# Block with a product-key expert layer: 24 instead of 32 rows of keys computed densely, and gathers of values that begin at dot 64

## What was changed

Only 24 rows of keys are computed. The 24 chunks going up and 24 going down leave eight megabyte chunks out on either side; the picks in rows 24 to 31 are gathered instead. The quads begin after gather 64 and come every 3.25 dots. The places of the index products, maps, gate batches, gain and second dense products are moved to suit: the second products run with quads 31 to 54 instead of 26 to 57. Buffers behind the smaller arena move.

```diff
-DENSE = 32
+DENSE = 24
...
-EARLY = 5 * TOPK
+EARLY = 4 * TOPK
...
-    return EARLY + 3 * k
+    return EARLY + 13 * k // 4
...
-INDEX_UP = {19: 0, 26: 1}
-WEIGHT_UP = 29
-MAP_QUADS = (6, 16)
-GATE_QUAD = 9
-GAIN_QUAD = 25
-DOWN_QUAD = 26
+INDEX_UP = {12: 0, 19: 1}
+WEIGHT_UP = 22
+MAP_QUADS = (11, 21)
+GATE_QUAD = 14
+GAIN_QUAD = 30
+DOWN_QUAD = 31
...
-UP_EXP = {1: 4, 5: 5, 9: 6, 13: 7, 18: 8, 22: 9, 27: 10, 31: 11}
-UP_GELU = {3: 0, 11: 1, 20: 2, 28: 3}
-HOT_DOTS = tuple(106 + 3 * b for b in range(GB))
-LAST_JOIN_DOT = 155
-DOWN_DOTS = tuple(quad_after(DOWN_QUAD + 8 * j + 7) + 4 for j in range(3))
-INDEX_OUT = {54 + 12 * w: w for w in range(HEADS)}
-INDEX_IN = {66 + 12 * w: w for w in range(HEADS)}
+UP_EXP = {1: 4, 5: 5, 9: 6, 13: 7, 18: 8, 22: 9}
+UP_GELU = {3: 0, 11: 1, 20: 2}
+HOT_DOTS = tuple(108 + 3 * b + b // 4 for b in range(GB))
+LAST_JOIN_DOT = 160
+DOWN_DOTS = (188, 207, 227)
+INDEX_OUT = {38 + 13 * w: w for w in range(HEADS)}
+INDEX_IN = {50 + 13 * w: w for w in range(HEADS)}
...
-WEIGHTS_OUT = {max(18 + 16 * w, 68 + 12 * w): w for w in range(HEADS - 1)}
-WEIGHTS_IN = {max(21 + 16 * w, 78 + 12 * w): w for w in range(HEADS - 1)}
+WEIGHTS_OUT = {max(18 + 16 * w, 52 + 13 * w): w for w in range(HEADS - 1)}
+WEIGHTS_IN = {max(21 + 16 * w, 62 + 13 * w): w for w in range(HEADS - 1)}
...
-        v_rows = [keys_sb[:, :], mixer[:, DENSE * TOK:DENSE * TOK + D], w_ring[:, 2, :], w_ring[:, 3, :]] \
+        v_rows = [keys_sb[:, :], mixer[:, 4 * D:5 * D], w_ring[:, 2, :], w_ring[:, 3, :]] \
...
-                if k in (50, 54):
+                if k in (50, 54, 58):
                     row_weight((k + 2) // 4)
-                if k == TAIL_QUAD:
-                    row_weight(HEADS - 1)
...
-            dots_gelu(4)
-            gate_exp(12)
-            gate_exp(13)
-            dots_gelu(5)
-            gate_exp(14)
-            gate_exp(15)
-            for w in range(6, HEADS):
-                if w == 9:
+            for k in range(QUADS):
+                for n in range(quad_after(k - 1) if k else EARLY - 2, quad_after(k) if k < QUADS - 1 else GATHERS + 1):
+                    if n - 2 in SELECT_DOTS and SELECT_DOTS[n - 2] > 9:
+                        gate_exp(SELECT_DOTS[n - 2])
+                    if n % TOPK == 0 and 3 * TOPK < n <= GATHERS:
+                        dots_gelu(n // TOPK - 1)
+                if k == QUADS // 2 - 1:
+                    for q in range(4):
+                        acc_out(q)
+                if k == GAIN_QUAD:
                     for q in range(4):
                         gain_rows(q)
-                if w == 10:
-                    for q in range(4):
-                        acc_out(q)
-                dots_gelu(w)
```

More of the change, by code:

```diff
@@ L230, in build @@
         u_rows = [ada_ring[:, i, :] for i in range(4)] + halves_of(mixedT[:, :, :])
-        v_rows = [keys_sb[:, :], mixer[:, DENSE * TOK:DENSE * TOK + D], w_ring[:, 2, :], w_ring[:, 3, :]] \
+        v_rows = [keys_sb[:, :], mixer[:, 4 * D:5 * D], w_ring[:, 2, :], w_ring[:, 3, :]] \
             + halves_of(hT[:, :, :]) + halves_of(mixedT[:, :, :]) + u_rows[0:4]
-        d_rows = [mixer[:, DENSE * TOK:DENSE * TOK + D]] + [w_ring[:, i, :] for i in range(4)] \
+        d_rows = [mixer[:, 4 * D:5 * D]] + [w_ring[:, i, :] for i in range(4)] \
             + [mixer[:, i * D:(i + 1) * D] for i in (0, 1, 3)]
-        EXTRA = DENSE * TOK + D
+        EXTRA = 5 * D
         value_w = [mixer[:, EXTRA + i * 512:EXTRA + (i + 1) * 512] for i in range(2)]
-        hot1 = [mixer[:, EXTRA + 1024 + i * 256:EXTRA + 1024 + (i + 1) * 256].rearrange("p (n b) -> p n b", n=8)
+        hot1 = [mixer[:, EXTRA + 1024 + i * 8 * DENSE:EXTRA + 1024 + (i + 1) * 8 * DENSE].rearrange("p (n b) -> p n b", n=8)
                 for i in range(2)]
@@ L1654, in join @@
                 v.tensor_tensor(part_, part_,
-                                bank[DENSE_BANKS[b % 2]][:, :].rearrange("p (t b) -> p b t", t=GTOK), ALU.mult
+                                bank[DENSE_BANKS[b % 2]][:, 0:GTOK * DENSE].rearrange("p (t b) -> p b t", t=GTOK), ALU.mult
                                 ).then_inc(s_join, 1)
```

## The computation

```python
def peer_ffn(t, w_q, sub_keys, u_tab, v_tab):
    q = (tf @ w_q).reshape(T, PEER_HEADS, 2, PEER_HALF)
    s = jnp.einsum('thpd,hpnd->thpn', q, sub_keys)
    sv, si = lax.top_k(s, PEER_TOPK)
    cand_s = (sv[:, :, 0, :, None] + sv[:, :, 1, None, :]).reshape(T, PEER_HEADS, PEER_TOPK * PEER_TOPK)
    cand_i = (si[:, :, 0, :, None] * PEER_N_KEYS + si[:, :, 1, None, :]).reshape(T, PEER_HEADS, PEER_TOPK * PEER_TOPK)
    top_s, pos = lax.top_k(cand_s, PEER_TOPK)
    idx = jnp.take_along_axis(cand_i, pos, axis=-1)
    g = jax.nn.softmax(top_s, axis=-1)
    ...
        u = u_tab[ic]
        act = jax.nn.gelu(jnp.einsum('cd,chkd->chk', xc, u))
        w = gc * act
        return jnp.einsum('chk,chkd->cd', w, v_tab[ic])
```

## The kernel as it stood

| what | value |
|---|---|
| time, median of three | 1728.61 us (1723.56 to 1731.72) |
| the profiled execution's own time | 1719.41 us |
| its span | 1717.5 us |
| TensorE matmul busy | 1334.3 us (78%) |
| VectorE busy | 1195.2 us (70%) |
| GpSimd busy | 878.8 us (51%) |
| granted TensorE clock, mean | 0.883 |
| moved by DMA | 633.90 MB, mean 369 GB/s |

### One profiled run, no edit

One profiled execution on the slowest core, in us unless ns is written; L12 is line 12 of the kernel. 1 busy time (PEld: TensorE's weight loads), 2 busy tenths in 40 slices (PEclk: granted clock), 3 DMA queues, 4 the chain that ended last, 5 costly groups with the idle time before them and its releaser, 6 DMA issues.

```text
span 1717.5 us, 18722 instructions
## 1 busy us (share of the span) xinstructions
PE 1334.3 (78%) x6900; PEld 937.9 (55%) x6900; DVE 1195.2 (70%) x2071; ACT 191.7 (11%) x401; POOL 878.8 (51%) x603
## 2 busy tenths in 40 slices
PE   6878997999999999974347676667776667777766
PEld 4437786887888888861013343434443434445532
DVE  7869898876599999997768788864453444434442
ACT  2013664002111111120000000000000000000000
POOL 3401232332244544546678888875555556455652
PEclk8999998999999999996767676788998889889988
DMA  9998887899798889969899999999999999999997
GB/s 380 421 420 312 319 328 296 363 422 364 301 367 344 305 347 386 351 261 393 327 378 372 367 402 386 393 377 407 389 416 403 408 385 408 404 379 405 404 368 307
DMA packets 108084, 633.90 MB, mean 369 GB/s; under 512 B 29130, under 2 KB 29386, under 8 KB 32458
## 3 DMA queue, kind: packets, MB, share of 16 engines
q0 software_dynamic: 73728, 397.69, 58.5%
q1 hardware_dynamic: 34272, 235.09, 34.3%
HBM read 769.84 MB, written 2.10 MB: 449 GB/s over the span
## 4 chain that ended last, share of the span: by engine, by line
DMA 29%; PE 25%; DVE 17%; POOL 15%; issue 13%; ACT 1%; POOLq 0%; DVEq 0%; SPq 0%; ACTq 0%
DMA ada_ring<-in_peer_u,lru_sq 21%; PE ps L830 13%; PE ps L626 9%; DVE ada_ring L1257 6%; DMA ada_ring<-in_w_ada 5%; POOL ada_ring L567 5%; DVE ada_ring L1623 3%; POOL w_ring L589 3%; POOL hT L589 2%; POOL mixedT L589 2%; POOL keys_sb L589 2%; DMA ada_ring<-in_peer_v,sqsum 1%; POOL mixer L589 1%; DMA w_ring<-in_w_chunks 1%; PE ps L798 0%
## 5 line engine op out<-in xcount | busy, mean ns | idle before, releaser
L567 POOL DMA_INDIRECT ada_ring<-in_peer_u,lru_sq x230 | 385.0, 1674 | 362.6 <-DVE picks L1623 286.0
L1623 DVE CUSTOM_DVE_ANT_0 ada_ring<-ada_ring,first 128x2048 f32<-128x2048 f32 x128 | 290.1, 2290 | 308.1 <-DMA ada_ring<-in_peer_u,lru_sq 308.1
L927 PE MATMUL ps<-keys_sb,mixer 128*32 128x512 f32 x248 | 158.7, 801 | 158.7 <-DMA w_ring<-in_peer_v,sqsum 158.7
L1623 DVE CUSTOM_DVE_ANT_0 ada_ring<-ada_ring,silu_row 128x2048 f32<-128x2048 f32 x102 | 230.2, 2288 | 62.7 <-DMA ada_ring<-in_peer_u,lru_sq 62.7
L927 PE MATMUL ps<-hT,mixer 128*32 128x512 f32 x496 | 158.8, 799 | 145.3 <-DMA mixedT<-in_peer_v,sqsum 145.3
L1257 DVE CUSTOM_DVE_ANT_0 ada_ring<-ada_ring,silu_row 128x2048 f32<-128x2048 f32 x96 | 226.4, 2369 | 31.6 <-DMA ada_ring<-in_w_ada 30.6
L895 PE MATMUL ps<-mixer,w_ring 128*128 128x256 f32 x1024 | 229.4, 382 | 5.8 <-DVE x2T L1663 5.8
L895 PEld LDWEIGHTS ps<-mixer,w_ring 128*128 128x128 f32 x1024 | 192.0, 190 | 50.4 <-issue 18.0
L626 PE MATMUL ps<-hT,w_ring 128*128 128x256 f32 x960 | 214.8, 384 | 3.2 <-DMA w_ring<-in_w_chunks 2.4
L626 PEld LDWEIGHTS ps<-hT,w_ring 128*128 128x128 f32 x960 | 183.1, 193 | 30.2 <-DMA w_ring<-in_w_chunks 2.8
L927 PEld LDWEIGHTS ps<-hT,mixer 128*32 128x32 f32 x496 | 39.6, 141 | 244.6 <-issue 244.6
(11 more groups left out here) (262 smaller groups left out, 1697.8 us busy)
## 6 DMA issues: line engine op xcount, KB each, us to landing
ada_ring<-in_w_ada SPq DMA_DIRECT2D x96, 1024.0 KB, 9.0
w_ring<-in_dense SPq DMA_DIRECT2D x55, 1024.0 KB, 8.9
w_ring<-in_w_chunks SPq DMA_DIRECT2D x48, 1024.0 KB, 9.4
w_ring<-in_w_qkv SPq DMA_DIRECT2D x16, 640.0 KB, 11.1
mixer<-in_dense SPq DMA_DIRECT2D x9, 1024.0 KB, 9.1
ada_ring<-in_peer_u,lru_sq POOLq DMA_INDIRECT x230, 12.7
x2T<-in_xT SPq DMA_DIRECT2D x1, 2048.0 KB, 8.1
first<-in_gates SPq DMA_DIRECT2D x1, 1024.0 KB, 14.2
```

Source lines behind the costliest of these rows:

```text
L567: g.indirect_dma_start(u_rows[u_slot(n)], None, peer_u, bass.IndirectOffsetOnAxis(ap=u_idx[:, n:n + 1], axis=0), bounds_check=NKEY * NKEY ...
L927: last = mm(bank[ACC_BANKS[q]][g_ * GROUP:(g_ + 1) * GROUP, :], value_w[w % 2][:, at_:at_ + GROUP], v_rows[quad_set(k) * 4 + g_][:, q * 51 ...
L1623: v.tensor_tensor_reduce(u_rows[slot], u_rows[slot], h_token[t], 1.0, 0.0, ALU.mult, ALU.add, dots[t][:, m:m + 1]).then_inc(s_u_used, 1)
```

## A guess before measuring

TensorE, and nearly VectorE, bound the dense ups, then the DMA engines bind to the end. 90 us more against 55 us saved gives +35 us, put at +30 us after small gains: 1758 us, between 1740 and 1772.

## On the chip

Run time went up by 1.9%.

The changed kernel took 1761.68 us (median of four, 1759.91 to 1762.43), the kernel before 1726.42 us beside it: a ratio of 1.0194, with a 95% interval of 1.0173 to 1.0216. By the medians that is 35 us slower, by the ratio 33 us, and clear of the noise either way. The profiled execution took 1759.91 us, its span is 1758.1 us.

A forecast was written before the change was run, and what follows sets the result against it.

The forecast's parts named there:

- The ups end 55 us earlier, and quads can follow at once: Dense chunks going up: eight fewer at 6.92 us each save 55 us, and the quads can start that early.
- A gather grows from 0.777 to 0.845 MB: All gathers: with 24 dense rows about 19.4% of picks fall in them, not 26%, so each gather moves more.
- The long stage runs at one rate, 386 GB/s, so that it grows by 90 us: First quad to end: DMA engines limit, 404 MB instead of 369 MB, 1047 us instead of 957 us.
- 55 us are saved at the front: Before the first quad: eight fewer up chunks on TensorE save 55 us, set against 90 us more later.
- A few microseconds come back, as quads fill gaps: While the last selections run, quads fill gaps, and larger early `peer_u` gathers hide under TensorE: +35 us becomes +30 us.
- The strongest way to the other side, a pace per gather and not per byte, with 1708 us: Long stage: 448 gathers at 2.2 us cost 35 us more against 55 us saved; any faster outcome given 0.05.

## Looking back

### Why the time came out as predicted, and the reckoning behind it did not

A dot is VectorE's product with one gathered row set of `peer_u`, a quad four gathers of `peer_v` with TensorE's products, the ups the dense chunks that TensorE multiplies first. Places are the dots and quads at which quads, gates and second dense products are issued.

The main cause first. The picks in the eight rows of keys that are no longer computed have to be fetched: 33.9 MB, nearly all of it in the stage in which the DMA engines are the limit. Fetching them in the kernel before, with nothing else changed, made it 41 us slower (ratio 1.0239). In the changed kernel, leaving the same picks out made it 36 us faster, back to the time of before (ratio 0.999). So in either kernel these bytes cost about as much as was measured, and at the new places what the change saves elsewhere it loses elsewhere:

| step from the kernel before | ratio to it | step |
|---|---|---|
| the picks of eight more rows gathered | 1.0239 | +41 us |
| and 24 chunks up and down instead of 32, quads still from gather 80, every three dots | 1.0086 | -26 us |
| and the new places, with quads from gather 64, every 3.25 dots: the change | 1.0194 | +19 us |

The steps are differences of the ratios, in us of the kernel before. How far each kernel had come by 1200 us shows the same. Its DMA packets up to then, first in the kernel before, then in the changed one:

```profile
DMA packets 71283, 432.23 MB, mean 360 GB/s; under 512 B 17692, under 2 KB 17948, under 8 KB 19996
```

```profile
DMA packets 68485, 432.39 MB, mean 360 GB/s; under 512 B 14870, under 2 KB 15126, under 8 KB 17174
```

Both had moved 432 MB. Of their totals, 633.90 and 650.92 MB, 202 and 219 MB were left: 17 MB more, which at the 400 GB/s of that part are about 43 us.

The prediction was 1758 us, in a range of 1740 to 1772, and 1762 us were measured. It forecast a slower kernel for the right reason, bytes in a DMA-bound stage. Point by point:

- **The ups end 55 us earlier, and quads can follow at once: held.** It reckoned 6.92 us a chunk from TensorE's busy chain; the ups ended at 697.6 us and the first gather of values moved from 760.4 to 705.6 us. The larger gathers of `peer_u` under the ups did not hold them up, as it said.
- **A gather grows from 0.777 to 0.845 MB: held.** The queue moved 431.56 MB in 512 gathers, 0.843 MB each.
- **The long stage runs at one rate, 386 GB/s, so that it grows by 90 us: the sum held, its price for bytes did not.** From the first quad to the end the stage grew from 957 to 1052 us, by 95 us. But the rate, taken as fixed because the busy share was 0.99, was no limit. The same program with larger gathers ran at 398 instead of 383 GB/s between 860 and 1160 us, and at 405 instead of 393 from 1560 to 1700 us, and so paid 41 us for 28.6 MB where the fixed rate says 74. The other extreme is wrong as well: at 410 GB/s, the highest rate that the stage already showed for 100 us, its 369 MB and these 28.6 would take 970 us instead of 957, 13 us more. The price lay between.
- **55 us are saved at the front: true there, and gone by 1200 us.** With the gathered bytes of before, fewer chunks and the earlier start at the new places were worth nothing (1725.6 against 1728.1 us). The line of the gathers of values, in windows, shows where it went (busy us, instructions; clock, DMA share, GB/s). First the kernel before, then the changed kernel, then the kernel with the first quads three dots apart and the last weight products later:

```profile
700.00:1200.00 500.00, 190.43 (x124) 0.76 0.95 369
```

```profile
700.00:1200.00 500.00, 175.06 (x124) 0.66 0.93 368
```

```profile
700.00:1200.00 500.00, 188.54 (x136) 0.69 0.97 388
```

  By 1200 us the changed kernel has issued 124 gathers of values, no more than the kernel before, which began 55 us later, and ten gathers of `peer_u` fewer. In between its quads go out every 3.25 dots instead of every three: it ran at 376 GB/s from 860 to 1160 us, where quads three dots apart reached 405 or more. That its second products come later may add to this and was not tried by itself. What goes with the time is the bytes moved: 24 dense rows at the old places had only 120 gathers of values out by 1200 us but 435.7 MB moved, and the kernel of the last line 442.8 MB; both ended earlier than the changed kernel with its 432.4 MB.
- **A few microseconds come back, as quads fill gaps: missed, with the wrong sign.** The new places cost 19 us. Setting the distance of the first 32 quads back to three dots (3.5 behind them), with what hangs on them, took 12 us off by the ratios; moving the weight products of the last four heads one quad later then took 12 more (ratio 1.0054). With its DMA engines kept fuller, computing 24 rows costs some 9 us, not 35.
- **The strongest way to the other side, a pace per gather and not per byte, with 1708 us: half true.** Up to some 1200 us the changed kernel issues its gathers at the same pace with and without the extra bytes (134 from 860 to 1160 us in both, at 376 and 341 GB/s). By 1200 us it has then moved 17 MB less than with them (415.5 against 432.4 MB), and is three gathers of `peer_u` further. Behind that the stage is bound by bytes, and there the 35 us arise.

So two errors met: the bytes were priced 33 to 41 us too high (74 against 41 us in the kernel before, 77 against 36 in the changed one), and the shorter ups and fewer chunks were credited with about as much that the new places did not let through. That the time was hit was in part luck, and says nothing for the single terms.

The Trainium skill, in "DMA: Bandwidth & Descriptors", section "Where 436 GB/s comes from", puts the ceiling of the ports of the on-chip memory at 435 GB/s. The traces agree in so far as no stretch of hundreds of microseconds came above it: the fullest ran at 408 GB/s. The same section says that for transfers from HBM the HBM side binds, at about 358 GB/s a core; here, with one core at work, the measured 400 to 408 GB/s over 400 us decide against that as a bound.

What stays open is what sets the pace from 860 to 1160 us in the changed kernel. GpSimd waited 48.7 us there for VectorE to free a slot of `peer_u`, in the kernel before 9.0 us. The waits of GpSimd for VectorE from 860 to 1160 us (us in total, times, longest) in the kernel before, in the changed one, and in the changed one with less of the gate work:

```profile
POOL ada_ring L567 <- DVE picks L1623: 9.0, 2, 6.0
```

```profile
POOL ada_ring L568 <- DVE picks L1620: 48.7, 8, 11.2
```

```profile
POOL ada_ring L568 <- DVE picks L1620: 64.1, 13, 10.1
```

Sparing VectorE some 30 us of its gate work let 142 gathers through instead of 134 where the bytes were few; in the changed kernel the wait grew to 64.1 us and the time stayed as it was. VectorE's work is then at most a part of it; the order in which GpSimd issues, the slots and the waits between engines were not taken apart.

### What to carry to other kernels

Before pricing added bytes by a stage's mean rate, look for the highest rate that the same kind of traffic reaches anywhere in the trace: a DMA share of 0.99 or 1.00 went with 383 and with 410 GB/s. The two rates bound the price: 74 and 13 us here, 41 measured. When work is taken out ahead of a DMA-bound stage, compare the bytes moved up to a fixed time, before and after, with what each kernel has to move in all: what is left then shows how much of the saving has reached the stage. A count of one kind of transfer can mislead: 120 gathers of values went with the shorter time, 124 with the longer. And when two streams of gathers share one issuer that takes them in order, the ratio in which they are interleaved is a bandwidth setting of its own: here 3.25 instead of three dots to a quad, with what hangs on them, cost more than ten microseconds.

### What the runs showed of the hardware

The busy share of the DMA engines and what they move are not the same thing. At a share of 0.99 the kernel before moved 383 GB/s from 860 to 1160 us; with more of each gather's rows really fetched, at the same count of packets (73,728) in the gathers' queue, it moved 398 GB/s at 1.00.

What a skipped row leaves in the queue can be read from the page's line of packets, first of the kernel before, then with those rows fetched as well:

```profile
DMA packets 108084, 633.90 MB, mean 369 GB/s; under 512 B 29130, under 2 KB 29386, under 8 KB 32458
```

```profile
DMA packets 108084, 667.76 MB, mean 378 GB/s; under 512 B 24994, under 2 KB 25250, under 8 KB 28322
```

There are 4136 packets under 512 B fewer at the same total, and 33.9 MB are just as many rows of 8 KB. So a pick whose index is out of bounds keeps its packet, but a small one in place of 8 KB. The page's line of HBM reads says 769.84 MB for both kernels and doesn't tell them apart; the bytes moved by the queue do. What that line counts for a skipped row is not shown here.
